# Two token tiles multiplied by quarters of w_kv, and the x transposes moved amid the products, in a hybrid decoder layer on eight cores

## The chip, the cores and the metric

The kernel runs on the 8 cores of one Trainium2 chip. All cores run one program on different rows: a pair of cores shares one prompt sequence, and each core also does one decode sequence. The metric is the device time in microseconds of the slowest core.

## The reference

One layer: RMSNorm of x, one wide input projection, then two mixers side by side (sparse attention in which a lightweight indexer picks 256 keys for each query; a gated short convolution), and an output projection with a residual. Cut to what the change touches, the K, V and indexer columns:

```python
def mixer_layer(x, pos, conv_buf, attn_fn, norm_in, w_in, g_q, g_k, g_kidx, w_conv, w_out):
    p = split_proj(rmsnorm(x, norm_in) @ w_in)
    q = partial_rope(rmsnorm(p["q"].reshape(...), g_q), pos, ROPE_DIM)
    k = partial_rope(rmsnorm(p["k"].reshape(...), g_k), pos, ROPE_DIM)
    v = p["v"].reshape(...)
    ki = partial_rope(rmsnorm(p["k_idx"], g_kidx)[:, :, None, :], pos, IDX_ROPE_DIM)[:, :, 0]
    wi = p["w_idx"] * (...)
    ...
    return x + mix @ w_out, k, v, ki, new_buf
```

d_model is 2048, a prompt sequence 2048 tokens, a head 128; K and V have 2 heads each, the indexer key 64 columns and the indexer weights 16.

## The kernel before

The program is written engine by engine, each an ordered list of instructions with semaphore waits; nothing reorders it. It has stages: K, V and indexer keys for all tokens of the sequence (17 tiles of 128 tokens; here "the K/V stage"), queries, the gates and the convolution with the decode sequence beside them, the sparse attention, and the output projection. The change lies in the first.

In the K/V stage a tile tt of x (128 tokens by 2048, f32, 1 MB) goes this way:

- SP loads it (`load_x`, L590) into one of five buffers. From tile 5 on the load waits until x tile tt-5 is scaled.
- ScalarE squares and sums it (`x_square`, L1684) and takes the root (L1686). VectorE takes the reciprocal (L1244) and scales the tile to bf16 (`x_scale`, L1247), into one of two buffers.
- TensorE transposes it in 16 blocks (`x_transposes`, L863) into two PSUM banks, eight blocks each. The one is copied out by ScalarE (`x_evict`, L1692), the other by VectorE (`x_evict`, L1254). There is one such pair of banks, so the next tile's transposes wait for both copies.
- TensorE multiplies it by w_kv (`kv_mm`, L882 and L883): for each of 16 slices of d_model 128x512 and 128x80 columns, the sums in two PSUM banks. Even and odd tiles have different pairs of banks, so tile n waits until tile n-2's are read.
- ScalarE reads the sums (`kv_evict`, L1704 to L1720: squares of k and of the indexer key, v, a root; for tiles that the core owns, the even ones and the last, two copies more, L1711 and L1712). VectorE normalises and rotates k (`kv_norm`, L1267 to L1290), POOL rotates the indexer key and makes bf16 copies (L713 to L726). TensorE transposes these (`kv_transposes`, L892), two tiles behind, and ScalarE copies them out (L1726). SP stores k, v and indexer keys of own tiles (L615, L618, L621).

w_kv comes in four quarters of d_model over POOL's queue (L672); w_q's first part is issued by POOL behind tile 4 (`load_q`, L695).

The order within the engines, tile by tile:

- TensorE: transposes of x tiles 0 and 1; then for each n products of tile n, transposes of x tile n+2, key transposes of tile n-2. The products of tile 0 wait for each quarter of w_kv in turn.
- VectorE: for each n copy of x tile n+2, normalisation of tile n, scaling of x tile n+4 (numbers from `x_ahead`).
- ScalarE: for each n reading of tile n's sums, copy of x tile n+2, copy of the keys of tile n-2, squaring of x tile n+5; after tiles 2 and 3 two squarings each.
- SP: x tiles 0 to 2, then tile 3 when tile 0 is scaled, tile 4 when tile 1 is; then the rest of the constants, the page table, and so on.

## Time and profile before

| what | value |
| --- | --- |
| three runs | 956.46, 971.71, 973.02 us, median 971.71 us |
| the profiled execution | 961.28 us |
| its span, first to last instruction, slowest core (core 5) | 959.4 us |
| spans of the eight cores | 952.1 to 959.4 us |
| TensorE busy in the span | 867.3 us (90%) |
| VectorE, ScalarE, POOL busy | 527.2, 505.0, 160.1 us |
| granted TensorE clock, mean of core 5 | 0.974 of full speed |

Durations are those of one profiled execution, on its slowest core; the 1.9 us between its time and the span lie around the program. A TensorE that is busy need not be at its peak, as matmuls are pipelined. A hole on an engine matters where another engine waits for what comes behind it. All on-chip tiles are called t in the trace and all PSUM banks psum, so lines tell them apart.

### The profile page before, as it was taken

What the parts mean: (1) busy time and instruction counts of PE and PEld (TensorE: products, weight loads), DVE (VectorE), ACT (ScalarE), POOL (GpSimd) and SP (SyncE); (2) the same over time, 40 slices, a digit from 0 to 9 for tenths busy, and PEclk for the clock granted to TensorE, in tenths of its full rate; (3) what the DMA queues carried; (4) which work ended last, traced back from release to release, by engine and by line L of the source; (5) the groups of instructions that cost most, each with busy time, mean ns of one, the idle gap of its engine ahead of it and who ended that gap; (6) DMA issues with size and microseconds to landing.
All of it is one profiled execution on the core that took longest, in us unless ns stands there. A gap on an engine that the chain in (4) does not pass through costs nothing.

```text
span 959.4 us, 19655 instructions; the slowest of 8 cores (952.1 to 959.4 us)
## 1 busy us (share of the span) xinstructions
PE 867.3 (90%) x7058; PEld 493.9 (51%) x7058; DVE 527.2 (55%) x1373; ACT 505.0 (53%) x914; POOL 160.1 (17%) x273
## 2 busy tenths in 40 slices
PE   4589899989999999999999999977778786799999
PEld 2356555445567667676754445533334344444444
DVE  3388752258854433445434778998395979111111
ACT  2488842246549997200147664468989885500000
POOL 2046641012112111122000000012111102110000
PEclk9799999999999999999999999999999999899999
DMA  8969519955126879699542222040000005595453
GB/s 196 284 204 203 173 38 166 156 98 92 23 45 115 145 128 164 103 160 166 103 88 45 45 44 45 2 89 1 1 2 1 1 1 89 132 190 162 142 143 115
DMA packets 28735, 98.32 MB, mean 102 GB/s; under 512 B 7257, under 2 KB 9313, under 8 KB 22881
## 3 DMA queue, kind: packets, MB, share of 16 engines
q0 software_dynamic: 9792, 59.05, 37.1%
q1 hardware_dynamic: 18850, 38.02, 13.1%
q8 instruction: 60, 0.98, 0.4%
q14 instruction: 33, 0.27, 0.1%
HBM read 145.22 MB, written 10.81 MB: 163 GB/s over the span
## 4 chain that ended last, share of the span: by engine, by line
PE 71%; ACT 12%; DMA 7%; DVE 5%; issue 3%; POOL 1%; SPq 0%; ACTq 0%; DVEq 0%; POOLq 0%
PE psum L1055 28%; PE psum L1227 12%; PE psum L914 10%; DMA t<-w_kv 3%; ACT t L1824 3%; ACT t L1826 3%; PE psum L964 3%; PE psum L882 3%; DVE t L1501 3%; PE psum L979 2%; DMA t<-xall 2%; PE psum L981 2%; DMA t<-t 2%; PE psum L943 2%; PE psum L1126 1%
## 5 line engine op out<-in xcount | busy, mean ns | idle before, releaser
L1055 PE MATMUL psum<-t,t 128*128 128x384 bf16 (+2 forms) x1920 | 301.1, 311 | 0.1
L1055 PEld LDWEIGHTS psum<-t,t 128*128 128x128 bf16 x1920 | 180.5, 98 | 99.1 <-issue 17.0
L1824 ACT ACTIVATE t<-psum 128x1024 bf16<-128x1024 f32 x140 | 140.8, 1027 | 46.1 <-PE psum L964 33.3
L1501 DVE TENSOR_SCALAR_CACHE_REDUCE t<-t,t 128x512 bf16<-128x512 f32 (+6 forms) x98 | 151.4, 1545 | 2.9
L914 PE MATMUL psum<-t,t 128*128 128x512 bf16 x512 | 117.0, 383 | 0.0
L1227 PE MATMUL psum<-t,t 128*128 128x512 bf16 x512 | 111.5, 379 | 0.0
L1826 ACT ACTIVATE t<-psum 128x1024 bf16<-128x1024 f32 x72 | 73.5, 1022 | 30.9 <-PE psum L981 30.8
L979 PE MATMUL psum<-t,t 128*128 128x512 bf16 x144 | 56.7, 394 | 32.2 <-DVE t L1517 12.5
L1671 DVE TENSOR_TENSOR t<-psum,t 128x512 f32<-128x512 f32 (+1 forms) x36 | 22.8, 634 | 114.2 <-PE psum L1227 107.2
L882 PE MATMUL psum<-t,t 128*128 128x512 bf16 x272 | 75.4, 397 | 7.8 <-DMA t<-w_kv 7.8
L1227 PEld LDWEIGHTS psum<-t,t 128*128 128x128 bf16 x512 | 49.7, 98 | 59.1
L914 PEld LDWEIGHTS psum<-t,t 128*128 128x128 bf16 x512 | 48.8, 99 | 54.7 <-issue 2.3
L1865 ACT ACTIVATE t<-psum 128x384 f32<-128x384 f32 (+2 forms) x48 | 23.0, 479 | 96.5 <-PE psum L1055 96.4
L964 PE MATMUL psum<-t,t 64*128 64x512 bf16 (+1 forms) x304 | 54.6, 372 | 16.1 <-ACT t L1826 11.9
L981 PE MATMUL psum<-t,t 128*128 128x512 bf16 x144 | 57.0, 396 | 0.0
L883 PE MATMUL psum<-t,t 128*128 128x80 bf16 x272 | 55.4, 204 | 0.0
L882 PEld LDWEIGHTS psum<-t,t 128*128 128x128 bf16 x272 | 27.6, 101 | 41.3 <-issue 13.3
L1018 PE MATMUL psum<-t,t 128*128 128x129 bf16 x576 | 45.9, 224 | 0.3 <-ACT t L1826 0.3
L1018 PEld LDWEIGHTS psum<-t,t 128*128 128x128 bf16 x576 | 38.5, 100 | 14.8 <-issue 6.0
L964 PEld LDWEIGHTS psum<-t,t 64*128 64x128 bf16 x304 | 14.3, 93 | 54.7 <-issue 52.3
L1684 ACT ACTIVATE t<-t 128x2048 bf16<-128x2048 f32 x17 | 32.4, 1907 | 16.3 <-DMA t<-xall 16.3
L1247 DVE SCALAR_TENSOR_TENSOR t<-t,t,t 128x2048 bf16<-128x2048 f32 x17 | 40.0, 2356 | 0.6
(213 smaller groups left out, 1130.2 us busy)
## 6 DMA issues: line engine op xcount, KB each, us to landing
t<-w_f POOLq DMA_DIRECT2D x20, 1024.0 KB, 11.8
t<-xall SPq DMA_DIRECT2D x17, 1024.0 KB, 17.3
t<-w_q POOLq DMA_DIRECT2D x4, 2048.0 KB, 18.1
t<-w_out POOLq DMA_DIRECT2D x4, 2048.0 KB, 18.0
t<-xall SPq DMA_DIRECT2D x32, 256.0 KB, 4.5
y_own<-t SPq DMA_DIRECT2D x32, 256.0 KB, 3.2
t<-w_kv POOLq DMA_DIRECT2D x4, 592.0 KB, 22.9
v_own<-t SPq DMA_DIRECT2D x8, 128.0 KB, 4.8
```

The source lines that it names most:

```text
L882: pe.matmul(ps[bk], lhsT=src[:, kt, t0:t0 + 128], rhs=Wkv[:, kt, 0:512], start=kt == 0, stop=kt == 15)
L883: ins = pe.matmul(ps[bk + 1][:, 0:80], lhsT=src[:, kt, t0:t0 + 128], rhs=Wkv[:, kt, 512:592], start=kt == 0, stop=kt == 15)
L914: ins = pe.matmul(ps[QBANK[m % 4]], lhsT=xnT_own[:, kt, i * 128:(i + 1) * 128], rhs=(WqB if b_ % 2 else WqA)[:, kt, :], start=kt == 0, sto ...
L964: ins = pe.matmul(dst[:, 512 * e + x * ncol:512 * e + (x + 1) * ncol], lhsT=QIT[64 * e:64 * e + 64, a, TORD[p], q, :], rhs=KIT[64 * e:64 * ...
L979: pe.matmul(half.rearrange("p (h t) -> p h t", h=4), lhsT=KT[:, gg, s_ * 128:(s_ + 1) * 128], rhs=QT[:, 4 * gg:4 * gg + 4, t * 128:(t + 1) ...
L981: ins = pe.matmul(half, lhsT=mask[:, s_ * 128:(s_ + 1) * 128], rhs=ID4, start=False, stop=True)
L1018: ins = pe.matmul(OUT[:, h // 2, h % 2, :], lhsT=PT[ORD[i] % 3][:, 512 * e + 128 * h:512 * e + 128 * (h + 1)], rhs=Vb[:, s_, gg, :], start ...
L1055: ins = pe.matmul(ps[bk][:, 0:nn], lhsT=Wf[l % NF][:, kt, sub * 128:(sub + 1) * 128], rhs=xnT_own[:, kt, c0:c0 + nn], start=kt == 0, stop= ...
L1227: ins = pe.matmul(ps[OBANK[j % 4]], lhsT=(MIXA if ft < 8 else MIXC)[:, ft % 8, i * 128:(i + 1) * 128], rhs=WO[c][:, ft, :], start=ft == 0, ...
L1501: chain(v.tensor_scalar(out=jb[:, 0:nk], in0=IS[p][:, 0:nk], scalar1=bis[:, 6:7], scalar2=None, op0=ALU.is_ge, op1=ALU.add, accum_out=bis[ ...
L1824: ac.activation(out=Rh[ORD[i] % 5], in_=PP[i % 2], func=AF.Relu)._wait_ge(s_qk, ORD[i] + 1).then_inc(s_rl, 1)
L1826: ac.activation(out=PT[ORD[i] % 3], in_=PP[i % 2], func=AF.Exp, scale=SCALE)._wait_ge(s_s, ORD[i] + 1).then_inc(s_ex, 1)
```

## The change

Nothing is computed otherwise; the same instructions stand in another order, with other waits.

- TensorE: tiles 0 and 1 are multiplied together, quarter by quarter of w_kv (`kv_mm_first`), with the transposes of x tile 2 ahead of the last quarter. From tile 2 on the transposes of x tile n+1 stand amid the products of tile n, behind the eighth slice (before: those of tile n+2 behind all of them).
- VectorE and ScalarE: x tile 1 is copied out ahead of the scaling (squaring) of x tile 2, and x tile 2 ahead of the loop. In the loop the copy of x tile n+1 stands ahead of tile n's normalisation (ahead of the reading of its sums). VectorE scales x tile n+3 behind tile n (before: n+4). Scaling and squaring of x tile 4 move from behind tile 1 to ahead of tile 2.
- SP: x tile 3 is loaded when the second quarter of w_kv is there, x tile 4 when the third is.

```diff
--- before.py
+++ after.py
@@ -595,9 +595,9 @@
             sp.dma_start(out=CONST[:, 0:N_ROT], in_=consts[:, 0:N_ROT]).then_inc(d_c, 16)
             load_x(2)
 
-            sp.wait_ge(s_xs, 1)
+            sp.wait_ge(d_wkv[1], 16)
             load_x(3)
-            sp.wait_ge(s_xs, 2)
+            sp.wait_ge(d_wkv[2], 16)
             load_x(4)
             sp.dma_start(out=CONST[:, N_ROT:], in_=consts[:, N_ROT:]).then_inc(d_cm, 16)
             sp.dma_start(out=ptb, in_=ptab).then_inc(d_ptb, 16)
@@ -864,21 +864,34 @@
                                            in_=xsb[tt % 2][:, kt * 128:(kt + 1) * 128], identity=ident_b)
                     ins.then_inc(s_ptr, 1)
 
+            def kv_mm_first():
+                pe.wait_ge(s_gc, 4)
+                for j in range(4):
+                    if j == 3:
+                        x_transposes(2)
+                    pe.wait_ge(d_wkv[j], 16)
+                    for n in range(2):
+                        if j == 0:
+                            pe.wait_ge(s_pevA, n + 1)
+                            pe.wait_ge(s_pevD, n + 1)
+                        src, t0 = xn_dst(n)
+                        for kt in range(4 * j, 4 * j + 4):
+                            pe.matmul(ps[2 * n], lhsT=src[:, kt, t0:t0 + 128], rhs=Wkv[:, kt, 0:512], start=kt == 0, stop=kt == 15)
+                            ins = pe.matmul(ps[2 * n + 1][:, 0:80], lhsT=src[:, kt, t0:t0 + 128], rhs=Wkv[:, kt, 512:592],
+                                            start=kt == 0, stop=kt == 15)
+                        if j == 3:
+                            ins.then_inc(s_kmm, 1)
+
             def kv_mm(n):
                 src, t0 = xn_dst(n)
                 bk = 2 * (n % 2)
                 pe.wait_ge(s_pevA, n + 1)
                 pe.wait_ge(s_pevD, n + 1)
-                if n < 2:
-
-                    pe.wait_ge(s_gc, 4)
-                if n >= 2:
-
-                    pe.wait_ge(s_kv, n - 1)
-                    pe.wait_ge(s_kst, n - 1)
+                pe.wait_ge(s_kv, n - 1)
+                pe.wait_ge(s_kst, n - 1)
                 for kt in range(16):
-                    if n == 0 and kt % 4 == 0:
-                        pe.wait_ge(d_wkv[kt // 4], 16)
+                    if kt == 8 and n < 16:
+                        x_transposes(n + 1)
                     pe.matmul(ps[bk], lhsT=src[:, kt, t0:t0 + 128], rhs=Wkv[:, kt, 0:512], start=kt == 0, stop=kt == 15)
                     ins = pe.matmul(ps[bk + 1][:, 0:80], lhsT=src[:, kt, t0:t0 + 128], rhs=Wkv[:, kt, 512:592],
                                     start=kt == 0, stop=kt == 15)
@@ -1174,12 +1187,10 @@
             pe.wait_ge(s_pc, NPC)
             x_transposes(0)
             x_transposes(1)
-            for n in range(17):
+            kv_mm_first()
+            for n in range(2, 17):
                 kv_mm(n)
-                if n + 2 < 17:
-                    x_transposes(n + 2)
-                if n >= 2:
-                    kv_transposes(n - 2)
+                kv_transposes(n - 2)
             for m in range(NQ):
                 q_mm(m)
                 if m < 2:
@@ -1583,15 +1594,19 @@
             x_scale(0)
             x_scale(1)
             x_evict(0)
+            x_evict(1)
             x_scale(2)
-            x_evict(1)
+            x_evict(2)
             v.wait_ge(d_c, 16)
             for n in range(17):
-                if n + 2 < 17:
-                    x_evict(n + 2)
+                if 2 <= n < 16:
+                    x_evict(n + 1)
+                if n == 2:
+                    x_scale(4)
                 kv_norm(n)
-                for tt in x_ahead(n, 4):
-                    x_scale(tt)
+                for tt in x_ahead(n, 3):
+                    if n != 1:
+                        x_scale(tt)
 
             v.wait_ge(d_ptb, 16)
             for c in range(4):
@@ -1868,16 +1883,20 @@
             x_square(0)
             x_square(1)
             x_evict(0)
+            x_evict(1)
             x_square(2)
-            x_evict(1)
+            x_evict(2)
             for n in range(17):
+                if 2 <= n < 16:
+                    x_evict(n + 1)
+                if n == 2:
+                    x_square(4)
                 kv_evict(n)
-                if n + 2 < 17:
-                    x_evict(n + 2)
                 if n >= 2:
                     kv_evict_T(n - 2)
                 for tt in x_ahead(n, 5):
-                    x_square(tt)
+                    if n != 1:
+                        x_square(tt)
             for m in range(NQ):
                 q_evict(m)
                 if m < 2:
```

TensorE at the place where tile 0 ends, before: t_77 holds the transposed own tiles (tile 0 here), t_78 those of tile 1, t_72 is w_kv, t_85 the scaled x tile 2. Two rows are the 512 and the 80 columns of one slice.

```order
L882 MATMUL psum<-t_72,t_77 128x512
L883 MATMUL psum<-t_72,t_77 128x80
L882 MATMUL psum<-t_72,t_77 128x512
L883 MATMUL psum<-t_72,t_77 128x80
L863 MATMUL psum<-t_44,t_85 128x128 x16
L882 MATMUL psum<-t_72,t_78 128x512
L883 MATMUL psum<-t_72,t_78 128x80
```

TensorE around the same transposes now, same names:

```order
L879 MATMUL psum<-t_72,t_78 128x512
L880 MATMUL psum<-t_72,t_78 128x80
L879 MATMUL psum<-t_72,t_78 128x512
L880 MATMUL psum<-t_72,t_78 128x80
L863 MATMUL psum<-t_44,t_85 128x128 x16
L879 MATMUL psum<-t_72,t_77 128x512
L880 MATMUL psum<-t_72,t_77 128x80
L879 MATMUL psum<-t_72,t_77 128x512
L880 MATMUL psum<-t_72,t_77 128x80
```

Three quarters of tile 1's products have come ahead of the transposes of x tile 2, and tile 0's last quarter stands behind them.

VectorE around tile 7, before, with what each waits for: t_80 is the buffer of x tile 10, t_78 the transposed x tile 9, t_97 and t_93 the indexer key and the k of tile 7.

```order
L1244 RECIPROCAL t_53<-t_53 128x1 [waits s_sdx]
L1247 SCALAR_TENSOR_TENSOR t_85<-t_80,t_53,t_87 128x2048 [waits s_ptr,s_rcx]
L1254 COPY t_78<-psum 128x1024 [waits s_kmm,s_ptr]
L1267 RECIPROCAL t_52<-t_52 128x3 [waits s_ksd]
L1273 SCALAR_TENSOR_TENSOR t_97<-psum,t_52,t_47 128x64 [waits s_kb,s_kd]
L1276 SCALAR_TENSOR_TENSOR t_93<-psum,t_52,t_47 128x128 x2
```

VectorE around tile 7 now; t_77 is the transposed x tile 8:

```order
L1265 COPY t_77<-psum 128x8x128 [waits s_ptr]
L1278 RECIPROCAL t_52<-t_52 128x3 [waits s_ksd]
L1284 SCALAR_TENSOR_TENSOR t_97<-psum,t_52,t_47 128x64 [waits s_kb,s_kd]
L1287 SCALAR_TENSOR_TENSOR t_93<-psum,t_52,t_47 128x128 x2
L1298 TENSOR_TENSOR t_102<-t_93,t_47 128x64 [waits s_kst,s_kr]
L1299 TENSOR_TENSOR t_104<-t_93,t_47 128x64
L1300 TENSOR_TENSOR t_93<-t_102,t_104 128x2x16 [waits s_kd]
L1301 TENSOR_TENSOR t_93<-t_102,t_104 128x2x16
L1255 RECIPROCAL t_53<-t_53 128x1 [waits s_sdx]
L1258 SCALAR_TENSOR_TENSOR t_85<-t_80,t_53,t_87 128x2048 [waits s_ptr,s_rcx]
L1265 COPY t_78<-psum 128x1024 [waits s_kmm,s_ptr]
```

The copy of x tile 9 and the scaling of x tile 10 stood ahead of tile 7's normalisation and stand behind it now; the wait s_ksd is for ScalarE's reading of tile 7's sums.

SP's first loads, as a difference:

```order
 L595 DMA t_47<-consts 128x1136
 L590 DMA t_82<-xall 128x2048
-L590 DMA t_83<-xall 128x2048 [waits s_xs]
-L590 DMA t_84<-xall 128x2048 [waits s_xs]
+L590 DMA t_83<-xall 128x2048 [waits d_wkv1]
+L590 DMA t_84<-xall 128x2048 [waits d_wkv2]
 L602 DMA t_47<-consts 128x566
 L603 DMA t_162<-ptab 128x1
```

The order on SP is as before; x tiles 3 and 4 wait for quarters of w_kv in place of the scalings of x tiles 0 and 1.

## Rows read from the trace of the kernel before

**Rows 1.** Stretches: length; busy us (instructions) of PE PEld DVE ACT POOL; clock, DMA share, GB/s.

```profile
64.00:91.00 27.00, 27.00 (x273) 16.92 (x272) 23.77 (x56) 24.89 (x68) 18.59 (x36) 1.00 0.99 225
104.00:134.00 30.00, 30.00 (x328) 18.33 (x330) 21.71 (x60) 21.73 (x77) 17.05 (x45) 0.99 0.17 60
```

**Rows 2.** Timeline of TensorE, 28 to 62 us: start, us, line, operation; idle before and releaser.

```profile
29.10 0.38 PE L882 MATMUL psum<-t,t 128*128 128x512 bf16 x1 [2.26 <-DMA t<-w_kv]
...
36.32 0.58 PE L882 MATMUL psum<-t,t 128*128 128x512 bf16 x1 [5.52 <-DMA t<-w_kv]
...
38.25 1.80 PE L863 MATMUL psum<-t,t 128*128 128x128 bf16 x16
...
46.30 1.59 PE L863 MATMUL psum<-t,t 128*128 128x128 bf16 x16 [2.22 <-DVE t L1247]
...
53.22 1.05 PE L863 MATMUL psum<-t,t 128*128 128x128 bf16 x16 [0.18 <-issue]
...
61.37 0.83 PE L863 MATMUL psum<-t,t 128*128 128x128 bf16 x12 [2.85 <-DVE t L1247]
```

**Rows 3.** Timeline of VectorE and ScalarE, 31 to 46 us.

```profile
31.83 2.35 DVE L1247 SCALAR_TENSOR_TENSOR t<-t,t,t 128x2048 bf16<-128x2048 f32 x1
...
40.24 1.00 ACT L1692 ACTIVATE t<-psum 128x1024 bf16<-128x1024 bf16 x1
...
41.14 1.90 ACT L1684 ACTIVATE t<-t 128x2048 bf16<-128x2048 f32 x1
...
43.69 2.35 DVE L1247 SCALAR_TENSOR_TENSOR t<-t,t,t 128x2048 bf16<-128x2048 f32 x1
```

**Rows 4.** Timeline of TensorE, transposes alone: x (L863) and keys (L892), 66 to 72 us.

```profile
66.51 1.06 PE L863 MATMUL psum<-t,t 128*128 128x128 bf16 x16
67.40 0.39 PE L892 MATMUL psum<-t,t 128*128 128x128 bf16 x4
71.65 0.56 PE L863 MATMUL psum<-t,t 128*128 128x128 bf16 x7
```

**Rows 5.** Timeline of ScalarE and VectorE: reading of tiles 1 and 2; VectorE behind tile 4.

```profile
44.18 0.28 ACT L1704 ACTIVATE t<-psum 128x128 bf16<-128x128 f32 x1 [0.72 <-PE psum L883]
...
45.32 0.30 ACT L1720 ACTIVATE t<-t,t 128x3 f32<-128x3 f32 x1
...
53.14 0.28 ACT L1704 ACTIVATE t<-psum 128x128 bf16<-128x128 f32 x1 [2.82 <-PE psum L883]
...
54.62 0.30 ACT L1720 ACTIVATE t<-t,t 128x3 f32<-128x3 f32 x1
...
69.66 0.18 DVE L1267 RECIPROCAL t<-t 128x3 f32<-128x3 f32 x1 [0.55 <-ACT t L1720]
...
71.56 0.15 DVE L1244 RECIPROCAL t<-t 128x1 f32<-128x1 f32 x1
...
74.01 0.68 DVE L1254 COPY t<-psum 128x1024 bf16<-128x1024 bf16 x1
```

**Rows 6.** Issues with median us to landing (x tile 3, w_q, x tile 13); timeline around them.

```profile
18.92 0.33 SPq L590 DMA_DIRECT2D t<-xall  x1
t<-xall SPq DMA_DIRECT2D x1, 1024.0 KB, 17.4
...
74.65 0.60 POOL L695 DMA_DIRECT2D t<-w_q  x1
t<-w_q POOLq DMA_DIRECT2D x1, 2048.0 KB, 21.5
t<-xall SPq DMA_DIRECT2D x1, 1024.0 KB, 21.5
...
86.20 1.91 ACT L1684 ACTIVATE t<-t 128x2048 bf16<-128x2048 f32 x1
...
91.02 0.18 ACT L1711 ACTIVATE t<-psum 128x16 f32<-128x16 f32 x1 [1.77 <-DMA ki_own<-t]
...
96.93 1.91 ACT L1684 ACTIVATE t<-t 128x2048 bf16<-128x2048 f32 x1 [3.44 <-DMA t<-xall]
```

## Prediction

> **What bounds the kernel now.** I read the busy time by stretches first [rows 1]. From 64 to 91 us TensorE is busy for 27.00 of 27.00 us, ScalarE for 24.89 and VectorE for 23.77: the K/V stage is bound by TensorE there, with the two others close behind. From 104 to 134 us, to the end of the stage, it is 30.00 of 30.00 again, and what follows is handed on by TensorE. So I take it that what this stage ends earlier or later, the program ends earlier or later. Then I read TensorE in order of time up to 62 us, for the holes [rows 2], and ScalarE and VectorE beside it, for who makes them [rows 3]. TensorE waits for the third quarter of w_kv until 29.10 us (2.26 us) and for the fourth until 36.32 us (5.52 us), with the first two token tiles at hand; it waits 2.22 us before the transposes of x tile 3 (46.30 us) and 2.85 us before those of x tile 5 (61.37 us), both for VectorE's scaling of x (L1247). In the full stretch a tile takes 71.65 - 66.51 = 5.14 us [rows 4]: 67.40 - 66.51 = 0.89 us for sixteen x transposes, 0.22 us for four of the keys at the same rate, and 4.03 us that are left for the products. Last, I followed a tile from its last product through ScalarE and VectorE [rows 5], and the stall at the load of w_q [rows 6].
>
> **The change part by part.**
>
> *Quarters of w_kv.* Tile 1's products with quarters 0 to 2 move into the holes before 36.32 us, and x tile 2's transposes too: its scaling ends at 31.83 + 2.35 = 34.18 us and the transposes take 1.80 us at the low clock (the row at 38.25 us), to 36.0 us. When the last quarter lands, eight pairs of products are left. Four took 38.25 - 36.32 = 1.93 us at that clock, so tiles 0 and 1 are through at 36.32 + 3.86 = 40.2 us; before, it was 38.25 + 1.80 + 4.03 = 44.1 us. Then comes tile 2, with x tile 3's transposes amid its products, and these wait for the scaling of x tile 3. That ended at 43.69 + 2.35 = 46.04 us, behind a squaring that began at 41.14 us; the squaring now no longer stands behind ScalarE's copy of x tile 2 (40.24 us, 0.9 us to the next start), so the scaling ends at 45.1 us. The first half of tile 2's products (2.0 us) fits between 40.2 and 45.1 us. With 0.26 us on to TensorE (46.04 to 46.30), 0.9 us of transposes and the other 2.0 us, tile 2 ends at 48.3 us; it ended at 53.22 - 0.18 = 53.04 us. That is 4.7 us at the full clock. At the half clock, which 1.59 us for sixteen transposes at 46.30 us shows beside 0.89 us, these last 2.9 us become some 5.2 us, and 2.4 us are gained. I take 4.5, near the upper end, as TensorE has run without a hole from 36.32 us; ends 2.4 and 4.7.
>
> *x tiles 3 and 4 held back on SP.* Tile 3's load was issued at 18.92 us and took 17.4 us [rows 6], so it landed at 36.3 us; ScalarE took it at 41.14 us. Now it is issued when the second quarter is there, at the latest at 29.10 - 2.26 = 26.84 us, as TensorE halts only for the third. SP's queue still holds x tile 2 then. If the landing moves by as much as the issue (7.9 us), it is 44.2 us and costs 3.9 us against a squaring at 40.3 us; if it only stays behind tile 2, as I take it, nothing. Less traffic beside the last quarters could gain something, at most the 5.52 us that TensorE waits for the last. I take 0. What stands behind on SP (constants, page table, x tiles 5 to 7) waits for the same landing and is asked for later.
>
> *The new order in the steady state.* This decides, I think. Before, VectorE copied x tile n+2 out ahead of tile n's normalisation; now it copies tile n+1 there, and VectorE's order reads: normalise tile n, scale x tile n+3, copy x tile n+2, normalise tile n+1. Tile n+2's products wait for that copy. So from the end of tile n's products to the start of tile n+2's runs a chain [rows 5]: 0.10 us to ScalarE (53.04 to 53.14); its reading of the bank, 53.14 to 54.92 = 1.78 us for an own tile, 44.18 to 45.62 = 1.44 us for another; normalisation 71.56 - 69.66 = 1.90 us; scaling 74.01 - 71.56 = 2.45 us; copy 0.68 us; 0.26 us to TensorE: 7.2 or 6.8 us. Then come tile n+2's products with x transposes amid them, 4.92 us. Two tiles take 12.1 or 11.8 us, on average 5.96 us a tile against 5.14 us. Before, the copy behind tile n's chain was the one that tile n+3 needed, so these 7 us lay beside 10.3 us of TensorE and never showed (27.00 of 27.00). The chain runs where there is an x tile left to scale, n = 2 to 13, ahead of tiles 4 to 15: 12 x 0.82 = +9.9 us. Ends: 0, if the copies were early, and +12 us, if every tile pays 1.0 us. I take 9.9, less one tile (0.8) that stands under the stall of the next part.
>
> *The load of w_q against x.* POOL issues the first part of w_q behind tile 4 at 74.65 us and it takes 21.5 us; x tile 13, issued just after it, takes 21.5 us too, while tile 12, issued behind tile 3, was clear of it [rows 6]. ScalarE waits 1.77 us for a store and 3.44 us for tile 13: 5.2 us. In the new order tile 12's load waits for the scaling of tile 7, which stands behind tile 4's normalisation: that ends 1.90 + 2.45 = 4.35 us after the normalisation's start, w_q follows it by 74.65 - 69.66 = 4.99 us. So tile 12 is issued 0.6 us ahead of w_q and takes tile 13's place. ScalarE took it at 86.20 us, 11.6 us after w_q, at the slower pace of three tiles 14 us after. If it lands 18 to 21.5 us after w_q's issue, ScalarE waits 4 to 7.5 us: -1.2 to +2.3. If it gets in ahead, up to -5.2. I take +1.2, near the place that tile 13 had. The Trainium skill (page "DMA: Bandwidth & Descriptors", section "🔬 Queues, rings and completion order") says that a DMA engine takes turns between the queues that have work, packet by packet; by that, tile 12 would land near w_q's own end and the term would be +2.3. The equal 21.5 us of w_q and tile 13 agree with it.
>
> The sum: -4.5 + 0 + 9.9 - 0.8 + 1.2 = +5.8 us. Against the profiled execution (961.28 us, span 959.4 us) that is 967.1 us. The three timed runs lie around it, from 956.46 to 973.02 us, their median (971.71 us) 10.4 us above it; the mean of the four is 965.6 us. As the new kernel's runs should scatter likewise, I set the +5.8 us on that mean: 971 us. That is within 2% (19 us), about what a measurement of this kernel can tell from no change.
>
> **The rivals.**
>
> *A. The early gain carries through.* If the chain does not close, the pace stays 5.14 us and 4.7 us are kept: 956.6 us, or 960.9 us on the mean. For it: all three engines have room for 5.14 us a tile [rows 1]. Against it: engines run in order, and the copy does stand behind the scaling. Chance 0.15.
>
> *B. The chain binds, but w_q no longer collides.* If x tile 12 slips in ahead, 5.2 us go where 1.2 us were added: 5.8 - 6.4 = -0.6, about 965 us. For it: the 0.6 us by which it is issued first. Against it: a tile takes far longer than 0.6 us to move (17.4 us for tile 3 from its issue). Chance 0.12.
>
> *C. The clock falls between tiles, and the kernel is slower by over 2%.* The chain leaves TensorE idle for 0.8 us a tile. At the half clock a tile's 4.92 us become 4.92 x 1.93 / 1.01 = 9.4 us, so two tiles take 16.4 us and one 8.2: +2.2 us more. From six such tiles on it is 961.3 + 5.8 + 13.2 = 980 us. For it: the clock was low after the 2.22 us hole at 46.30 us [rows 2]. Against it: it was at its full level from 64 to 91 us (granted clock 1.00), right after the 2.85 us hole at 61.37 us, and 0.8 us is far less. Chance 0.08. The Trainium skill ("TensorE: Matmul & The Clock Gate", section "A second HAM failure mode: psum-queue depth-cycling") describes a kernel whose short but frequent idle spells between groups of matmuls make the clock swing between its two levels; that would be this rival, and no row here shows it.
>
> **How the numbers follow.** Forecast 0.65, A 0.15, B 0.12, C 0.08. Within the forecast the terms reach from about +2 (clock full, chain partly early) to +12 us (half of the early gain, the chain's upper end, tile 12 last); on runs that scatter from 956.5 to 973.0 us that is 958.5 to 985 us. A and B on the lower runs reach below; 957 us takes in half of A. C lies inside on the profiled execution and above on the median. Range 957 to 985 us. Faster by over 2% needs 19 us, which no case gives: 0.02. Slower by over 2%: C and a little of the forecast's tail, 0.09. Within 2%: 0.89.
>
> **What would show it.** Right: tile 1's first products run before 30 us, tiles 0 and 1 are through near 40 us, tile 2 near 48 us; then TensorE waits ahead of the products of most of tiles 4 to 15 for VectorE's copy of x, at a pace near 5.9 us; VectorE is idle ahead of its normalisations; ScalarE waits for x tile 12, not 13; the first q products start some 6 us later than before. Wrong: TensorE without holes at 5.1 us a tile from 64 to 91 us (A); no wait for x behind w_q (B); a granted clock under 0.95 in that stretch (C); the last quarter of w_kv well before 36 us, or x tile 3 late, which would change the first two terms.

## The result, and the profile after

The changed kernel takes 969.16 us (median of six runs, 968.16 to 971.22). Against runs of the kernel before that were taken beside it the ratio is 1.0124, 95% interval 1.0105 to 1.0143: it is slower by a little over 1%, measurably, though by less than 2%. By that ratio the kernel before stands at 957.3 us there. Of its six times, 971.71, 973.02 and 1055.32 us lie more than 1.5% above the lowest, as executions do in which one die runs at a lower clock, and are left out of the ratio; the others lie at 956.5 to 959.4 us. The profiled execution of the changed kernel took 968.16 us, 6.9 us more than that of before, with a span of 966.3 us on its slowest core, core 7.

The stretches of core 7, to set beside [rows 1] (length; busy us and instructions of TensorE, its weight loads, VectorE, ScalarE, POOL; clock, DMA share, GB/s):

```profile
64.00:91.00 27.00, 23.77 (x239) 14.78 (x238) 19.03 (x44) 20.10 (x53) 14.97 (x29) 1.00 0.83 185
104.00:134.00 30.00, 25.90 (x247) 16.31 (x246) 19.78 (x48) 18.93 (x62) 14.44 (x28) 0.94 0.08 26
```

TensorE had no idle time in these stretches before; now it idles for 3.23 of 27 us and 4.10 of 30 us, and VectorE and ScalarE are less busy too. Nothing is full: the engines wait for one another. TensorE in order of time on core 7 (start, us, line, operation; idle before and releaser), to set beside [rows 2, 4]:

```profile
33.37 1.87 PE L863 MATMUL psum<-t,t 128*128 128x128 bf16 x16 [2.47 <-DVE t L1258]
...
43.93 1.05 PE L863 MATMUL psum<-t,t 128*128 128x128 bf16 x16 [1.71 <-DVE t L1258]
...
46.84 0.39 PE L905 MATMUL psum<-t,t 128*128 128x128 bf16 x4
...
50.66 1.05 PE L863 MATMUL psum<-t,t 128*128 128x128 bf16 x16 [1.42 <-DVE t L1258]
...
57.80 1.06 PE L863 MATMUL psum<-t,t 128*128 128x128 bf16 x16
...
69.59 0.38 PE L895 MATMUL psum<-t,t 128*128 128x512 bf16 x1 [1.34 <-ACT t L1731]
...
82.08 0.38 PE L895 MATMUL psum<-t,t 128*128 128x512 bf16 x1 [1.68 <-DVE t L1265]
...
97.69 0.38 PE L895 MATMUL psum<-t,t 128*128 128x512 bf16 x1 [4.99 <-DVE t L1265]
```

Tile 2's products end at 46.84 us, 6.2 us earlier than the 53.04 us of before; the forecast said 48.3. But x tiles 3, 4 and 5 are transposed at 43.93, 50.66 and 57.80 us against 46.30, 53.22 and 61.37: only 2.4 to 3.6 us earlier. And from 69.59 us on TensorE waits ahead of every second tile's products: at 69.59 us for ScalarE's reading of a bank (L1731), from 82.08 us on for VectorE's copy of x (L1265). One such chain, over all engines, to set beside [rows 5]:

```profile
74.50 0.39 PE L905 MATMUL psum<-t,t 128*128 128x128 bf16 x4
74.87 0.28 ACT L1719 ACTIVATE t<-psum 128x128 bf16<-128x128 f32 x1 [1.59 <-PE psum L896]
...
76.36 0.30 ACT L1735 ACTIVATE t<-t,t 128x3 f32<-128x3 f32 x1
...
76.69 0.17 DVE L1278 RECIPROCAL t<-t 128x3 f32<-128x3 f32 x1 [1.95 <-ACT t L1735]
...
78.59 0.15 DVE L1255 RECIPROCAL t<-t 128x1 f32<-128x1 f32 x1
...
81.04 0.68 DVE L1265 COPY t<-psum 128x1024 bf16<-128x1024 bf16 x1
```

Read it from the top. Tile 6's products end at 74.50 us; ScalarE starts to read its sums at 74.87 us, and its root (L1735) lets VectorE normalise at 76.69 us. At 78.59 us VectorE turns to the reciprocal and the scaling of the next x tile (L1255, L1258), and only at 81.04 us to the copy, for which the products of tile 8 start at 82.08 us [1.68 us idle]. That is 7.58 us from products to products, and 4.92 us of products make 12.50 us for two tiles. The table of waits of core 7 up to 142 us (who for whom: us in total, times, longest) has the same two waits, VectorE's normalisation for ScalarE's root and the products for VectorE's copy:

```profile
DVE t L1278 <- ACT t L1735: 26.8, 12, 5.2
...
PE psum L895 <- DVE t L1265: 12.6, 5, 5.0
```

The stall by w_q and x, to set beside [rows 6], ScalarE and VectorE:

```profile
91.11 0.18 ACT L1726 ACTIVATE t<-psum 128x16 f32<-128x16 f32 x1 [2.91 <-DMA ki_own<-t]
...
92.21 0.17 DVE L1278 RECIPROCAL t<-t 128x3 f32<-128x3 f32 x1 [5.18 <-ACT t L1735]
...
93.98 1.91 ACT L1699 ACTIVATE t<-t 128x2048 bf16<-128x2048 f32 x1 [1.32 <-DMA t<-xall]
```

ScalarE waits 2.91 us for a store of indexer keys, so the normalisation waits 5.18 us, and then 1.32 us for x tile 13. Either holds TensorE, which idles 4.99 us before 97.69 us, to the same time: VectorE's copy, behind the normalisation, ends at 97.24 us, and ScalarE's copy, behind the squaring of x tile 13, at 97.22 us. The issues of x tile 12, w_q and x tile 13 on core 7, with their us to landing:

```profile
68.70 0.34 SPq L590 DMA_DIRECT2D t<-xall  x1
t<-xall SPq DMA_DIRECT2D x1, 1024.0 KB, 7.2
...
69.19 0.60 POOL L695 DMA_DIRECT2D t<-w_q  x1
t<-w_q POOLq DMA_DIRECT2D x1, 2048.0 KB, 21.5
...
74.22 0.34 SPq L590 DMA_DIRECT2D t<-xall  x1
t<-xall SPq DMA_DIRECT2D x1, 1024.0 KB, 19.6
```

x tile 12, issued 0.49 us ahead of w_q (0.5 us on every core), is there in 7.2 us; x tile 13, issued 5.0 us behind it, takes 19.6 us.

To compare kernels I read one mark in each profile: the start of the first product of the queries, which ends the K/V stage, as a mean over the eight cores. Single cores scatter by 1 to 9 us, so differences of a microsecond say little. "x7" is the start of the transposes of x tile 7, on core 5 (core 7 for the changed kernel). It scatters too: before, before_q_late and before_q9 run the same instructions up to there, and stand at 71.65, 70.16 and 69.12 us.

| kernel | ratio to before, 95% interval | end of stage, us | x7, us |
| --- | --- | --- | --- |
| before | 1 | 132.0 | 71.65 |
| the change | 1.0124 [1.0105, 1.0143] | 139.5 | 71.60 |
| start_only | 1.0003 [0.9983, 1.0023] | 130.5 | 69.15 |
| steady_only | 1.0118 [0.9982, 1.0254] | 141.9 | |
| vec_copy_first | 0.9970 [0.9910, 1.0029] | 135.3 | |
| both_copy_first | none | 134.7 | |
| before_q_late | 0.9953 [0.9932, 0.9975] | 126.8 | 70.16 |
| after_q_late | 1.0044 [1.0031, 1.0058] | 137.0 | |
| start_only_q_late | 0.9961 [0.9946, 0.9976] | 127.0 | |
| both_q_late | 0.9973 [0.9960, 0.9987] | 128.5 | |
| scale_ahead | 0.9985 [0.9968, 1.0002] | 127.9 | 69.83 |
| scale_ahead_q9 | 0.9950 [0.9933, 0.9968] | 125.4 | 69.83 |
| before_q9 | 0.9958 [0.9943, 0.9973] | 125.5 | 69.12 |
| old_x_waits | 1.0109 [1.0084, 1.0134] | 141.0 | |
| early_sq_q9 | 0.9926 [0.9913, 0.9939] | 124.7 | 70.64 |
| before_early_sq_q9 | 0.9858 [0.9800, 0.9915] | 120.5 | 64.98 |
| start_early_sq_q9 | 0.9878 [0.9826, 0.9930] | 122.2 | 65.97 |

### The profile page after: what moved, and what is told of

Same layout as the page of the kernel before. It is cut to its first block, busy times and chain, and to the rows that moved or that the text cites. A ratio compares the mean times of both kernels' runs of the same rounds, so it can differ in the third digit from the quotient of the medians.

```text
span 966.3 us, 19654 instructions; the slowest of 8 cores (954.7 to 966.3 us)
## 1 busy us (share of the span) xinstructions
PE 868.1 (90%) x7058; PEld 493.5 (51%) x7058; DVE 527.0 (55%) x1373; ACT 506.6 (52%) x914; POOL 164.2 (17%) x273
## 4 chain that ended last, share of the span: by engine, by line
PE 70%; ACT 12%; DVE 7%; DMA 6%; issue 3%; SPq 0%; POOL 0%; ACTq 0%; DVEq 0%; POOLq 0%
PE psum L1068 28%; PE psum L1238 11%; PE psum L927 10%; ACT t L1839 3%; ACT t L1841 3%; PE psum L977 3%; DVE t L1512 3%; DMA t<-xall 3%; PE psum L992 2%; DMA ki_own<-t 2%; PE psum L895 2%; PE psum L994 2%; DMA t<-t 2%; PE psum L956 2%; DVE t L1258 1%
## 5 line engine op out<-in xcount | busy, mean ns | idle before, releaser
L1068 PEld LDWEIGHTS psum<-t,t 128*128 128x128 bf16 x1920 | 180.5, 98 | 99.1 <-issue 17.0
L927 PE MATMUL psum<-t,t 128*128 128x512 bf16 x512 | 117.0, 383 | 0.0
L1238 PE MATMUL psum<-t,t 128*128 128x512 bf16 x512 | 111.5, 379 | 0.0
L992 PE MATMUL psum<-t,t 128*128 128x512 bf16 x144 | 56.6, 393 | 32.1 <-DVE t L1528 12.5
L895 PE MATMUL psum<-t,t 128*128 128x512 bf16 x240 | 66.7, 391 | 18.1 <-DVE t L1265 12.6
L1238 PEld LDWEIGHTS psum<-t,t 128*128 128x128 bf16 x512 | 49.7, 98 | 59.1
L927 PEld LDWEIGHTS psum<-t,t 128*128 128x128 bf16 x512 | 48.8, 99 | 54.8 <-issue 2.4
L994 PE MATMUL psum<-t,t 128*128 128x512 bf16 x144 | 57.0, 396 | 0.0
L896 PE MATMUL psum<-t,t 128*128 128x80 bf16 x240 | 48.6, 203 | 0.0
L895 PEld LDWEIGHTS psum<-t,t 128*128 128x128 bf16 x240 | 24.0, 100 | 46.1 <-issue 22.0
L1031 PEld LDWEIGHTS psum<-t,t 128*128 128x128 bf16 x576 | 38.6, 100 | 14.8 <-issue 6.0
L1258 DVE SCALAR_TENSOR_TENSOR t<-t,t,t 128x2048 bf16<-128x2048 f32 x17 | 40.0, 2353 | 0.6
L992 PEld LDWEIGHTS psum<-t,t 128*128 128x128 bf16 x144 | 14.2, 99 | 50.2 <-issue 41.5
```

Source lines behind the costliest of these rows:

```text
L895: pe.matmul(ps[bk], lhsT=src[:, kt, t0:t0 + 128], rhs=Wkv[:, kt, 0:512], start=kt == 0, stop=kt == 15)
L927: ins = pe.matmul(ps[QBANK[m % 4]], lhsT=xnT_own[:, kt, i * 128:(i + 1) * 128], rhs=(WqB if b_ % 2 else WqA)[:, kt, :], start=kt == 0, sto ...
L992: pe.matmul(half.rearrange("p (h t) -> p h t", h=4), lhsT=KT[:, gg, s_ * 128:(s_ + 1) * 128], rhs=QT[:, 4 * gg:4 * gg + 4, t * 128:(t + 1) ...
L994: ins = pe.matmul(half, lhsT=mask[:, s_ * 128:(s_ + 1) * 128], rhs=ID4, start=False, stop=True)
L1031: ins = pe.matmul(OUT[:, h // 2, h % 2, :], lhsT=PT[ORD[i] % 3][:, 512 * e + 128 * h:512 * e + 128 * (h + 1)], rhs=Vb[:, s_, gg, :], start ...
L1068: ins = pe.matmul(ps[bk][:, 0:nn], lhsT=Wf[l % NF][:, kt, sub * 128:(sub + 1) * 128], rhs=xnT_own[:, kt, c0:c0 + nn], start=kt == 0, stop= ...
```

## The experiments

### One half of the change at a time

start_only: the quarters with their copies and x waits, but the loops' order of before. Against the changed kernel (TensorE and VectorE; ScalarE's loop goes back likewise):

```diff
 kv_mm_first()
+x_transposes(3)
 for n in range(2, 17):
     kv_mm(n)                    # without x_transposes(n + 1) inside
+    if n + 2 < 17: x_transposes(n + 2)
     kv_transposes(n - 2)
 # VectorE, in the loop
-if 2 <= n < 16: x_evict(n + 1)
+if 1 <= n < 15: x_evict(n + 2)
 kv_norm(n)
-for tt in x_ahead(n, 3): ...
+for tt in x_ahead(n, 4): x_scale(tt)
```

> The changed kernel with the loop of before: x tile n+2 transposed behind tile n's products, copied out by VectorE ahead of tile n's normalisation and by ScalarE behind the reading of its sums, scaling of x tile n+4; the start by quarters of w_kv and SP's waits stay as changed. If VectorE's chain (normalise, scale, copy) makes the loss, the pace from 64 to 91 us is back at 5.14 us a tile, and the early gain of 4 to 5 us remains: 0.3 to 0.5% faster than the kernel before. If the start by quarters, or the x loads held back by SP, makes the loss, it stays about 1% slower than before.

steady_only: the start and the x waits of before, and the changed loops from tile 2 on. Against the changed kernel, TensorE alone:

```diff
-kv_mm_first()
-for n in range(2, 17):
+for n in range(17):
     kv_mm(n)
+    if n == 0: x_transposes(2)
```

> The kernel before with the changed loop alone: transposes of x tile n+1 amid tile n's products from tile 2 on, copies of x tile n+1 ahead of tile n, scaling of x tile n+3; the start (tile 0, x tile 2's transposes, tile 1) and SP's waits as before. If the chain makes the loss, it is slower than the changed kernel by the early gain, so 1.4 to 1.8% slower than the kernel before, at 5.9 us a tile, with TensorE waiting for VectorE's copy of x. If the loss comes from the start, it runs as the kernel before.

The start alone takes as long as the kernel before (1.0003), the loops alone as long as the whole change (1.0118, a wide interval, but its stage ends at 141.9 us, the latest of all). On core 5 x transposes come 5.14 us apart in the one (64.00, 69.15, 74.29 us) and 12.50 us apart for two tiles in the other (73.69, 86.19 us). So the loops' order makes the loss, and the start, which I had put at 4.5 us, moves the end of the stage by 1.5 us; the 0.3 to 0.5% that start_only was expected to win did not come.

### Is it the copy behind the scaling?

vec_copy_first: VectorE alone, in the loop of the changed kernel. both_copy_first: the same, and on ScalarE the copy of x tile n+2 ahead of the squarings.

```diff
 for n in range(17):
-    if 2 <= n < 16: x_evict(n + 1)
-    if n == 2: x_scale(4)
+    if n == 2: x_evict(3); x_scale(4)
     kv_norm(n)
+    if 2 <= n < 15: x_evict(n + 2)
     for tt in x_ahead(n, 3): ...
 # ScalarE, in both_copy_first
-    if 2 <= n < 16: x_evict(n + 1)
-    if n == 2: x_square(4)
+    if n == 2: x_evict(3); x_square(4)
     kv_evict(n)
     if n >= 2: kv_evict_T(n - 2)
+    if 2 <= n < 15: x_evict(n + 2)
     for tt in x_ahead(n, 5): ...
```

> The changed kernel with one step moved on VectorE alone: from tile 2 on the copy of x tile n+2 stands between tile n's normalisation and the scaling of x tile n+3, not behind that scaling. That takes 2.45 us out of the chain. If the chain binds, two tiles then take 9.5 us by it, less than TensorE's 10.3 us, so the pace falls from 5.9 us to what TensorE or ScalarE allow (5.14 to 5.5 us), and the kernel is 0 to 0.5% faster than before. If splitting the products around the transposes is what costs, the pace stays at 5.9 us and the kernel 1.2% slower.

> As the run with VectorE's copy moved, and on ScalarE too the copy of x tile n+2 stands ahead of the squaring of x tile n+5. If ScalarE's copy behind its squaring is the next bound, this is faster than the run with VectorE's copy alone, by up to 0.3 us a tile or 0.4%; if VectorE's place was all, the two are the same within 0.2%. If neither copy matters, 1.2% slower than before as the changed kernel.

With VectorE's copy first the ratio is 0.9970, no longer told from 1, and the stage ends 4.2 us earlier than in the changed kernel; from 65.00 to 81.44 us a tile takes 5.48 us (core 5). That is the chain: the same instructions, one of them ahead of another. With both copies first there is no ratio; the profile ends the stage at 134.7 us, 0.6 us earlier, which is within the scatter. The rest of the loss sits in one place, which ScalarE and TensorE of vec_copy_first show (core 5):

```profile
89.02 1.91 ACT L1700 ACTIVATE t<-t 128x2048 bf16<-128x2048 f32 x1 [7.89 <-DMA t<-xall]
...
91.26 1.00 ACT L1708 ACTIVATE t<-psum 128x1024 bf16<-128x1024 bf16 x1
...
92.81 0.58 PE L895 MATMUL psum<-t,t 128*128 128x512 bf16 x1 [8.08 <-ACT t L1708]
```

ScalarE waits 7.89 us for x tile 12, its copy of x tile 9 stands behind that squaring, and TensorE idles 8.08 us. Here x tile 12 was issued at 69.42 us, 2.3 us behind w_q (67.15 us), and took 19.4 us. That points to w_q.

### w_q out of the way

Four kernels (before, the change, start_only, both_copy_first) with the first part of w_q issued by POOL behind tile 11:

```diff
-if n == 4: load_q(0)
+if n == 11: load_q(0)
```

> The kernel before, with the first part of w_q issued by POOL behind tile 11 in place of tile 4. Theory (the load of w_q shares the DMA with x tiles 13 and on, and TensorE's hole near 101 us is the price): the hole of 3.0 to 3.7 us before the x transposes near 101 us goes, no hole over 1 us is left from 64 us to the end of the stage, the first q product starts some 4 us earlier than 132.0 us (mean of the cores), and the ratio is about 0.996. Rival (the DMA is busy with x anyway, and w_q has only taken the blame): the hole stays and the ratio is 1.000. Third: w_q now comes too late for the first q product; TensorE then waits for w_q at 128 us or later, and the gain is lost.

> The changed kernel, with the first part of w_q issued by POOL behind tile 11 in place of tile 4. Theory (two separate losses, the chain through VectorE and the stall by w_q): the hole of 2.7 to 5.0 us near 95 us becomes one of the chain's (about 2 us at most), the pace of about 6.2 us a tile stays, the first q product starts some 2 to 3 us earlier than 139.5 us, and the ratio to the kernel before is 1.007 to 1.010. Rival (the slow pace is itself an effect of the DMA queue): the pace falls to 5.1 us a tile with w_q out of the way, and the ratio is below 1.000.

> Only the start of the change (quarters of w_kv for tiles 0 and 1; the loop's order as before), with the first part of w_q issued behind tile 11. Theory (the early gain is eaten by the wait for x behind w_q): the 1.4 us that the start alone gains by 60 us now shows at the end, so that the first q product starts 1 to 2 us earlier than in the kernel before with the late w_q; ratio to before about 0.994. Rival (the x loads pace the stage): it starts no earlier than in the kernel before with the late w_q, and the ratio is that kernel's.

> The whole change, but with VectorE's and ScalarE's copies of x tile n+2 ahead of the scalings and squarings that follow tile n's normalisation, and the first part of w_q issued behind tile 11. Theory (the changed order can keep the early gain once the copy is ahead of the scaling and w_q is out of the way): the hole of 3.4 to 6.6 us near 94 us goes, the pace is 5.1 to 5.4 us a tile, the first q product starts at 128 to 131 us (mean of the cores), and the ratio is 0.990 to 0.996. Rival (the transposes amid the products cost something of their own in every tile): no hole near 94 us but the pace stays above 5.5 us a tile, and the ratio is 1.000 or more.

In the kernel before, TensorE is full from 91 to 104 us now (core 5):

```profile
91.00:104.00 13.00, 13.00 (x138) 8.38 (x136) 12.05 (x24) 12.80 (x40) 9.99 (x17) 1.00 0.34 117
```

The stage ends at 126.8 us, 5.2 us earlier, ratio 0.9953. The third case of the expectation showed a little: six cores wait 0.5 to 1.25 us for w_q at the end. The changed kernel gains only 2.5 us by the same edit, and its pace stays (TensorE, core 7), though its ratio, 1.0044, is better than the 1.007 to 1.010 expected:

```profile
70.41 0.38 PE L895 MATMUL psum<-t,t 128*128 128x512 bf16 x1 [1.34 <-ACT t L1731]
...
82.91 0.38 PE L895 MATMUL psum<-t,t 128*128 128x512 bf16 x1 [1.69 <-DVE t L1265]
...
95.41 0.38 PE L895 MATMUL psum<-t,t 128*128 128x512 bf16 x1 [1.86 <-DVE t L1265]
```

From 82.91 to 95.41 us are 12.50 us, and so on to 120.42 us: 6.25 us a tile, where 5.14 was the pace before. So the pace is no effect of the DMA. And x tile 12 and the tiles behind it land in 5.2 to 5.5 us now (core 7), where x tile 13 took 19.6 us beside w_q. In the changed kernel w_q costs less, I think because the slower x pipeline asks for its tiles later; no run shows that alone. Between the two late kernels lies what the start and the loop do without w_q: +10.2 us.

start_only_q_late missed its expectation: 127.0 against 126.8 us, no earlier. Its rival held: what the start wins by 60 us is not there at the end. both_q_late missed in part: the hole near 94 us went, but the pace is 5.48 us a tile, above the 5.1 to 5.4 expected, and the ratio 0.9973 is above 0.990 to 0.996. Its x transposes (core 5) show why:

```profile
72.10 1.05 PE L863 MATMUL psum<-t,t 128*128 128x128 bf16 x16 [0.26 <-DVE t L1258]
...
77.24 1.06 PE L863 MATMUL psum<-t,t 128*128 128x128 bf16 x16
...
83.05 1.05 PE L863 MATMUL psum<-t,t 128*128 128x128 bf16 x16 [0.26 <-DVE t L1258]
```

5.14 us, then 5.81 us, in turn; where it is long, the transposes, which stand amid the products, wait for the scaling, which stands behind the normalisation. The row gives that wait as 0.26 us of the 0.67; the ends of matmuls are modelled, and the rest shows as no idle time.

### Scaling one tile further ahead, and w_q behind tile 9

```diff
 # VectorE, in both_copy_first
-for tt in x_ahead(n, 3): ...
+for tt in x_ahead(n, 4): ...
 # POOL, in scale_ahead_q9 and before_q9
-if n == 4: load_q(0)
+if n == 9: load_q(0)
```

> The whole change with both copies of x tile n+2 ahead (as in the run with the copies first), and VectorE scaling x tile n+4 behind that copy in place of n+3, so that the scaling of x tile n+3 stands ahead of tile n's normalisation; w_q behind tile 4 as before. Theory (with the copies moved, what is left over 5.14 us a tile is the scaling that x transposes amid the products wait for): the pace is 5.1 to 5.2 us a tile from 70 to 90 us, the hole by w_q near 94 us stays and is 5 to 9 us (what is won ahead of it is lost there), and the first q product starts at 130 to 134 us, the ratio is 0.997 to 1.002. Rival (the pace of 5.5 us comes from ScalarE, which squares ahead of the reading): the pace stays at 5.4 to 5.5 us and ScalarE is what the normalisation waits for.

> The same kernel with the first part of w_q issued by POOL behind tile 9. Theory (early gain, chain and w_q are the only three terms): no hole over 1 us after 70 us, the pace is 5.1 to 5.2 us a tile, the first q product starts at 123 to 125 us, 2 to 3 us earlier than in the kernel before with the late w_q (126.8 us), and the ratio is about 0.993. Rival (ScalarE bounds the pace): the first q product starts at 127 us or later, ratio 0.996 to 0.998, no better than the kernel before with the late w_q.

> The kernel before with w_q behind tile 9 instead of 4. Theory: no stall by w_q near 100 us, and w_q is there in time, so that the wait of 0.9 to 1.1 us that some cores had ahead of the first q product with w_q behind tile 11 goes too; first q product at about 126.5 us, ratio 0.994 to 0.996. Rival: at tile 9 w_q meets the last x tiles and 1 to 3 us of the stall come back; ratio about 0.998.

The pace comes to 69.83, 74.98, 80.36, 85.51, 90.89 us, 5.27 us a tile (scale_ahead_q9, core 5): better than 5.48, still above 5.14, with no wait in TensorE's rows that would name the rest; this stays open. scale_ahead ended its stage earlier than expected (127.9 us, not 130 to 134) with holes of only 1.3 to 2.7 us between 92 and 98 us, not 5 to 9. scale_ahead_q9 beats the kernel before (0.9950, where 0.993 was expected), but before_q9, which is the kernel before with one number changed, does as well (0.9958, 125.5 against 125.4 us). Tile 2 ends 3.9 us earlier (46.11 against 49.98 us, core 5) and nothing of it is left. That was the open question: where does the early gain go? ScalarE, VectorE and TensorE of scale_ahead_q9 at tiles 3 and 4 (core 5):

```profile
43.21 1.05 PE L863 MATMUL psum<-t,t 128*128 128x128 bf16 x16 [1.71 <-DVE t L1258]
...
43.85 1.02 ACT L1708 ACTIVATE t<-psum 128x1024 bf16<-128x1024 bf16 x1 [2.18 <-PE psum L863]
...
44.77 1.90 ACT L1700 ACTIVATE t<-t 128x2048 bf16<-128x2048 f32 x1
...
47.13 0.16 DVE L1255 RECIPROCAL t<-t 128x1 f32<-128x1 f32 x1 [1.69 <-ACT t L1702]
...
47.33 2.35 DVE L1258 SCALAR_TENSOR_TENSOR t<-t,t,t 128x2048 bf16<-128x2048 f32 x1
...
49.93 0.27 PE L863 MATMUL psum<-t,t 128*128 128x128 bf16 x2 [1.42 <-DVE t L1258]
```

This goes round from tile to tile: transposes of x tile 3, ScalarE's copy (43.85), its squaring of x tile 4 (44.77), root, VectorE's scaling (47.33), transposes of x tile 4 at 49.93 us, 6.72 us after those of x tile 3. In before_q9 the same two lie 6.72 us apart as well (44.91 and 51.63 us). The products have no part in it. TensorE's early products only let it wait for x.

### x tiles 3 and 4 at the old time

old_x_waits: SP's two waits of before, the rest as changed.

```diff
-sp.wait_ge(d_wkv[1], 16)
+sp.wait_ge(s_xs, 1)
 load_x(3)
-sp.wait_ge(d_wkv[2], 16)
+sp.wait_ge(s_xs, 2)
 load_x(4)
```

> The changed kernel, but with x tiles 3 and 4 loaded when x tiles 0 and 1 are scaled, as before. Theory (holding them back costs nothing and gains about 1 us at the last quarter of w_kv, which the chain through VectorE hides later): the last quarter lands 1 us later (near 36 us), tile 2 ends up to 1 us later, and the ratio to the kernel before is that of the whole change within 0.2% (1.010 to 1.014). Rival (the hold-back delays x tiles for the whole stage): the first q product starts 2 us or more earlier and the ratio falls below 1.010.

1.0109 against 1.0124, intervals that overlap: the hold-back costs nothing and gains nothing that shows.

### The squaring of x tile 3 ahead of the reading of tile 0

If that loop takes the early gain, then x tiles 3 and 4 must be squared and scaled before it begins.

```diff
 # ScalarE (in before_early_sq_q9 x tile 3 alone)
 x_evict(2)
+x_square(3)
+x_square(4)
 for n in range(17):
     kv_evict(n)
 # VectorE
 x_evict(2)
+x_scale(3)
+x_scale(4)
 for n in range(17):
     kv_norm(n)
```

The later squarings and scalings follow at n+5 and n+4, so that at the start each comes a tile earlier.

> The mended new order (copies first, scaling of x tile n+4, w_q behind tile 9), and ScalarE squares x tiles 3 and 4 ahead of the reading of tile 0's sums, VectorE scales them ahead of tile 0's normalisation. Theory (tile 2 ended 6 us earlier, but the x tiles behind it only some 2 us, because the squaring of x tile 3 stands behind the reading of tile 0, and from there copy, squaring, root, scaling and transposes make a loop of 6.7 us a tile): x tile 3's transposes start at 39 to 41 us instead of 43.2 to 44.3 us, the 1.42 us holes of tiles 3 to 5 go, the transposes of x tile 7 start 4 to 6 us earlier than at 69.1 us, the first q product starts at 120 to 122 us (125.4 us without), and the ratio is 0.989 to 0.992. Rival (the x tiles themselves arrive no sooner): ScalarE waits for x tiles 5 to 8 by DMA instead, the transposes of x tile 7 stay within 2 us of 69 us, ratio 0.994 to 0.996.

> The kernel before with w_q behind tile 9 and with x tile 3 squared ahead of the reading of tile 0's sums (later squarings and scalings one tile earlier at the start alone). Theory: the 1.1 to 2.3 us holes before the transposes of x tiles 3 to 5 shrink, but the products of tile 1 still follow the last quarter of w_kv, so that at most 2 to 4 us are gained: first q product at 122 to 124 us, ratio 0.992 to 0.994. Rival: as the DMA paces the x tiles, no change against the run with w_q behind tile 9 (125.5 us, 0.996).

> The start alone (quarters of w_kv for tiles 0 and 1, the loop's order as before), with w_q behind tile 9 and with x tiles 3 and 4 squared and scaled early. Theory: as with the mended new order, 120 to 122 us and 0.989 to 0.992, as at 5.14 us a tile both orders of the loop are bound by TensorE; this would show that of the change the quarters are worth something and the transposes amid the products nothing. Rival: the old order of the loop keeps a hole ahead of each x transpose, and the first q product starts 2 us or more later than with the mended new order.

In the kernel before it does more than expected: 5.0 us earlier than before_q9, ratio 0.9858 (0.992 to 0.994 expected), the lowest of all, with a wide interval. From tile 0 on TensorE (core 5) waits for w_kv and then for nothing:

```profile
35.92 0.58 PE L882 MATMUL psum<-t,t 128*128 128x512 bf16 x1 [4.59 <-DMA t<-w_kv]
...
44.63 1.06 PE L863 MATMUL psum<-t,t 128*128 128x128 bf16 x16
...
49.55 1.06 PE L863 MATMUL psum<-t,t 128*128 128x128 bf16 x16
```

The holes before the transposes of x tiles 3 to 5 [rows 2] are gone, and x7 is at 64.98 us. So the place of the squarings and scalings, not the loads of x, paced the start. With the quarters (start_early_sq_q9) it is 0.9878 and 122.2 us, no better; but VectorE there scales x tile 4 too ahead of tile 0's normalisation, and tile 2's products wait 2.22 us for that (43.66 us, core 5), so what the quarters alone are worth on top is not shown. In the changed order the expectation failed (0.9926 and 124.7 us, where 0.989 to 0.992 and 120 to 122 were expected): x tile 3's transposes came at 49.06 us, not at 39 to 41. TensorE and VectorE (core 5):

```profile
39.01 2.35 DVE L1258 SCALAR_TENSOR_TENSOR t<-t,t,t 128x2048 bf16<-128x2048 f32 x1
...
41.74 2.35 DVE L1258 SCALAR_TENSOR_TENSOR t<-t,t,t 128x2048 bf16<-128x2048 f32 x1
...
44.41 0.60 DVE L1287 SCALAR_TENSOR_TENSOR t<-psum,t,t 128x128 f32<-128x128 f32 x2
...
45.16 0.58 PE L895 MATMUL psum<-t,t 128*128 128x512 bf16 x1 [5.28 <-DVE t L1287]
...
49.06 1.13 PE L863 MATMUL psum<-t,t 128*128 128x128 bf16 x13
```

The scaling of x tile 3 is over at 41.4 us, but its transposes now stand amid tile 2's products, and these wait 5.28 us until VectorE, which scales x tile 4 first, has taken tile 0's sums out of their bank (L1287). The order that puts x transposes amid the products ties them to that bank as well.

## Why the prediction was wrong

The forecast was +5.8 us and a time of 971 us; the time came out at 969.16 us, but as a change of +1.24%, near 12 us by the ratio, +6.9 us between the two profiled executions, +7.5 us at the end of the stage. That the time fits is luck: a base set too high and a change put too low cancel in it. Beside the median given for the kernel before (971.71 us) 971 us means no change.

- *The base.* The step "I set the +5.8 us on that mean" failed. The mean of four runs (965.6 us) was drawn up by the two high times named with the result; the profiled execution (961.28 us) was the better base, and its own sum (967.1 us) lies within 1.1 us of the profiled execution after.
- *Quarters of w_kv, -4.5 us.* This step failed most. Up to "tile 2 ends at 48.3 us" it was borne out and more (46.84 us). The step from there, to count the earlier end of tile 2 as the stage's gain, was wrong. What ran last into tiles 3 to 6 was the pipeline of x, not the products, and x tile 3 moved by 2.4 us between the two profiles. At the end of the stage the start gained 1.5 us (start_only), and lost 0.2 us with w_q out of the way (127.0 against 126.8). The rows for it were there: the holes at 46.30 and 61.37 us in [rows 2] wait for the scaling, and the stage's first stretch had to be followed along x.
- *x tiles 3 and 4 held back, 0.* Borne out by old_x_waits.
- *The new order, +9.9 us.* The mechanism was right: the copy stood behind the scaling, and moving it gave 4.2 us back. The pace was put too low: 6.25 us a tile, not 5.96. I averaged the chains of own and other tiles (12.1 and 11.8 us for two tiles), but VectorE serves both in one order, and from 82.08 us on TensorE's waits for the copy stand ahead of own tiles alone: the longer chain sets the pace of both. It measured 12.50 us, with 0.37 us instead of 0.10 from the end of the products to ScalarE. The number of tiles was put too high: that pace holds for eight (after_q_late, 70.41 to 120.42 us: 50.0 us against 41.1 at 5.14, so 8.9 us), not twelve. At the end of the stage the loop costs 10.0 us (127.0 to 137.0 with w_q late), so +9.1 us came out nearly right by two errors that cancel. The clock, of rival C below, is a part of the 10.0 us.
- *w_q, +1.2 us.* Wrong in sign and in the tile. x tile 12 was issued 0.49 us ahead of w_q, as worked out, but did not take tile 13's place: it landed in 7.2 us. ScalarE waits for x tile 13 as before, and for 4.2 us with the store in place of 5.2. At the end of the stage w_q cost 5.2 us in the kernel before (132.0 to 126.8) and 2.5 us in the changed one (139.5 to 137.0): -2.7 us. The Trainium skill ("DMA: Bandwidth & Descriptors", "🔬 Queues, rings and completion order") has an engine take turns between queues. That a 2 MB load beside x holds x up is what the late w_q shows (TensorE idle for 3.94 us of 91 to 104 us on core 5 before, none after), but the +2.3 us that I worked out by turns did not come, and did not follow from them: a load of half w_q's size, issued ahead of it, need not last until w_q's end. The rows do not settle the turns: x tile 13, issued 5.0 us behind w_q, landed 3 us after w_q's own end.

Together: -4.5 + 9.9 - 0.8 = +4.6 us was forecast for start and loop, +10.2 us measured with w_q late (start +0.2, loop +10.0); w_q +1.2 against -2.7. The sum at the end of the stage is +7.5 us. It reaches the end of the program: the mean span of the eight cores is 5.8 us longer, the slowest 6.9 us. The ratio of the timed runs says near 12 us, as the profiled execution of before (961.28 us) lies 4 us above the 957.3 that the ratio implies, and that of the change 1 us below its median; why the one of before took longer stays open.

Of the rivals, A (the early gain carries, pace 5.14) fell with the pace. B's condition held, as x tile 12 did slip in ahead, but the stall came at x tile 13 again, shorter (4.2 us for 5.2) but not gone. C (the clock) did not come at 64 to 91 us, where the granted clock was 1.00 with holes of 1.3 and 1.7 us. At 104 to 134 us it came in part: the mean granted clock of core 7 was 0.94 against 0.99, and it was below 0.95 on seven of the eight cores. On core 7:

```profile
124.36 0.38 PE L895 MATMUL psum<-t,t 128*128 128x512 bf16 x1 [2.05 <-DVE t L1265]
...
127.38 1.69 PE L863 MATMUL psum<-t,t 128*128 128x128 bf16 x16
```

After the 2.05 us hole at 124.36 us the granted clock was 0.55 from 125 to 128 us, which is mostly the lower level (1.2 GHz), and tile 14's products with the x transposes amid them took 6.57 us; after the equal hole at 111.86 us it stayed at 1.00, and tile 12's took 4.91 us. So one such fall cost 1.7 us, and a hole of that length does not always bring one. The Trainium skill ("TensorE: Matmul & The Clock Gate", "A second HAM failure mode: psum-queue depth-cycling") names frequent spells of idleness between groups of matmuls as a cause of such swings; the stretch from 64 to 91 us does not show it, the fall after 124.36 us agrees with it.

## What to carry to other kernels

When a step lets an engine finish one item earlier, follow the next items' inputs, not the engine: here tile 2's products ended 4 to 6 us earlier, x tile 3 came some 2 us earlier, and the stage ended 0 to 1.5 us earlier. An engine that works in order and serves two pipelines ties them together: look at what stands in front of the instruction that the bottleneck waits for, and move that one alone first (one copy here, one squaring there; a load issued some tiles later). And a large load that is needed late is to be issued late: w_q behind tile 9 or 11 instead of 4 was worth 0.4 to 0.5%, and in the kernel before x tile 3's squaring ahead of tile 0's reading, with the next squarings and scalings a tile earlier, about another 1%, while the change as it was made cost 1.2%.

## What the runs showed of the hardware

POOL's cast of the indexer key (L723, 128x64) takes 2.31 us when VectorE's scaling has just begun, and ends 0.1 us after it. In the kernel before (core 5):

```profile
71.74 2.35 DVE L1247 SCALAR_TENSOR_TENSOR t<-t,t,t 128x2048 bf16<-128x2048 f32 x1
71.88 2.31 POOL L723 CAST t<-t 128x64 bf16<-128x64 f32 x1
```

With VectorE's copy out of PSUM in that place (both_q_late, core 5) the same cast takes 0.24 us, and so it does in all 17 tiles (the median before is 2.31 us):

```profile
73.65 0.68 DVE L1265 COPY t<-psum 128x1024 bf16<-128x1024 bf16 x1
...
73.97 0.24 POOL L723 CAST t<-t 128x64 bf16<-128x64 f32 x1
...
74.43 2.43 DVE L1258 SCALAR_TENSOR_TENSOR t<-t,t,t 128x2048 bf16<-128x2048 f32 x1
```

The Trainium skill ("SBUF — State Buffer", "Who interferes with whom") says that a VectorE instruction with two inputs in SBUF keeps a POOL instruction that reads SBUF out until it is through; the scaling has two (x and the norm's weights), and the trace agrees. POOL was busy for 18.59 us of 64 to 91 us before and for 7.06 us in both_q_late. Whether that is worth any time was not tried.
